# Last output projection of a hybrid decoder step: seven products of block sums in place of eight

**Trace summary.** The page is one execution under the profiler, slowest core; times in us unless marked ns, Lnnn a source line. Parts: engine busy times, 40 slices in busy tenths (PEclk is TensorE's granted clock), DMA queues, the critical chain, the costliest instruction groups (busy, mean ns, idle before and its releaser), DMA issues.

```text
span 1778.0 us, 36716 instructions
## 1 busy us (share of the span) xinstructions
PE 1730.4 (97%) x14433; PEld 1355.1 (76%) x14433; DVE 1083.8 (61%) x2347; ACT 895.7 (50%) x1369; POOL 219.0 (12%) x305
## 2 busy tenths in 40 slices
PE   6999999999999999999999999999999999999996
PEld 4888876788677867787677777887777777778885
DVE  6634636574557546774767876566766677674343
ACT  6545442453355444552335665555655556564442
POOL 1410010111011011101014202111001100011110
PEclk8999999999999999999999999999999999999998
DMA  9523322552255225542355533333223323234432
GB/s 307 153 74 96 84 54 83 167 178 78 60 166 178 72 54 172 182 152 90 111 164 175 197 95 89 89 84 106 71 79 86 83 71 82 78 101 125 116 95 101
DMA packets 270549, 204.50 MB, mean 115 GB/s; under 512 B 8116, under 2 KB 254080, under 8 KB 269136
## 3 DMA queue, kind: packets, MB, share of 16 engines
q1 hardware_dynamic: 251200, 131.71, 26.7%
q0 software_dynamic: 19232, 71.13, 11.8%
HBM read 168.05 MB, written 38.80 MB: 116 GB/s over the span
## 4 chain that ended last, share of the span: by engine, by line
PE 90%; DVE 6%; DMA 1%; ACT 1%; issue 1%; SPq 0%; POOL 0%; DVEq 0%; ACTq 0%; POOLq 0%
PE PP L609 60%; PE PP L858 8%; PE PP L638 3%; PE BS L702 3%; PE BS L512 2%; PE B L1049 2%; PE BS L762 2%; PE B L733 2%; PE B L512 1%; PE BS L1008 1%; PE PP L1142 1%; DVE W L1852 1%; PE B L784 1%; PE BS L760 1%; DVE AR L2079 1%
## 5 line engine op out<-in xcount | busy, mean ns | idle before, releaser
L609 PE MATMUL PP<-H,W 128*128 128x280 f16 (+1 forms) x8640 | 1051.8, 281 | 0.7 <-ACT AR L1563 0.7
L609 PEld LDWEIGHTS PP<-H,W 128*128 128x128 f16 x8640 | 833.5, 98 | 185.0 <-issue 20.0
L1228 ACT ACTIVATE W<-W,SCL 128x1024 f16<-128x1024 f32 x240 | 262.6, 1138 | 308.5 <-DVE SCL L1783 266.3
L1852 DVE SCALAR_TENSOR_TENSOR W<-W,SCL 128x1024 f16<-128x1024 f32 x240 | 310.6, 1304 | 132.6 <-ACT W L1228 128.0
L1217 ACT ACTIVATE wjunk<-W 128x2048 bf16<-128x2048 f32 x120 | 227.7, 1898 | 15.2 <-DMA W<-in_w_out_a 10.1
L858 PE MATMUL PP<-O,W 128*128 128x280 f16 x1536 | 189.2, 283 | 1.6 <-DVE W L1852 0.7
L858 PEld LDWEIGHTS PP<-O,W 128*128 128x128 f16 x1536 | 147.4, 98 | 41.4 <-issue 7.1
L1611 ACT ACTIVATE AR<-AR,QF 128x128 f32<-128x128 f32 x128 | 61.6, 482 | 59.7 <-DVE AR L2433 59.7
L609 PE MATMUL PP<-O,W 128*128 128x280 f16 x576 | 69.7, 282 | 0.5 <-DVE AR L2345 0.5
L2027 DVE SCALAR_TENSOR_TENSOR AR<-AR,B 128x512 f32<-128x512 f32 x32 | 23.9, 748 | 73.1 <-PE B L733 51.2
L1363 ACT COPY AR<-BS 128x512 f32<-128x512 f32 (+1 forms) x20 | 11.7, 584 | 108.6 <-PE BS L762 86.6
(11 more groups left out here) (356 smaller groups left out, 1880.1 us busy)
## 6 DMA issues: line engine op xcount, KB each, us to landing
W<-in_w_in_a SPq DMA_DIRECT2D x48, 1024.0 KB, 6.0
W<-in_w_in_b SPq DMA_DIRECT2D x32, 1024.0 KB, 6.2
out<-AR POOLq DMA_DIRECT2D x36, 512.0 KB, 4.7
AR<-in_state_gla POOLq DMA_DIRECT2D x32, 512.0 KB, 5.7
W<-in_w_out_b SPq DMA_DIRECT2D x16, 1024.0 KB, 6.0
W<-in_w_out_a SPq DMA_DIRECT2D x16, 512.0 KB, 5.3
W<-in_w_out_a SPq DMA_DIRECT2D x32, 256.0 KB, 3.9
W<-in_w_kv SPq DMA_DIRECT2D x8, 1024.0 KB, 5.9
```

The lines of the kernel that those rows point to most:

```text
L609: last = mm(PP[j % 2][:, c, 0:cols], w[:, k, :], x[:, c * cols:(c + 1) * cols], start=s_, stop=e)
L1228: A(w_parts(j % 2)[0][:, ks], W[:, j % 2, ks], ACT.Copy, scale=SCL[:, j % 4, 0:1]).then_inc(w_hi, 1)
L1852: STT(out=low[:, ks], in0=W[:, j % 2, ks], scalar=SCL[:, j % 4, 0:1], in1=high[:, ks], op0=ALU.mult, op1=ALU.subtract).then_inc(w_ready, 1)
```

**Old kernel.**

| what | value |
|---|---|
| time, median of 3 runs | 1779.07 us (1777.83 to 1780.91) |
| span of the profiled execution | 1778.0 us |
| PE busy | 1730.4 us, 97% |
| PEld busy (weight loads) | 1355.1 us, 76% |
| DVE (VectorE) busy | 1083.8 us, 61% |
| ACT (ScalarE) busy | 895.7 us, 50% |
| POOL (GpSimd) busy | 219.0 us, 12% |

**Task.**

```python
def swa_layer(x, k, v, norm_w, w_in, sinks, w_out, attend):
    h = rmsnorm(x, norm_w)
    q, gate = jnp.split(h @ w_in, [Q_WIDTH], axis=-1)
    o = attend(...).reshape(B, L, Q_WIDTH)
    return x + (o * jax.nn.silu(gate)) @ w_out
...
    return rmsnorm(x, norm_f), ...
```

**Patch.** The 16 output tiles and 16 input tiles are taken in pairs. For the twelve middle output tiles, six pairs, a pair of outputs (even and odd block row) by a pair of column halves (272 columns each) is a product of 2x2 matrices of blocks, and it is made of seven products of sums of blocks in place of eight. A product is 8 input pairs by 3 float16 products, 24 matmuls of 272 columns. The sums of activation blocks, the forms, are four per input pair; GpSimd makes them once, from O, and ScalarE and VectorE split them in place of O. The four differences of weight blocks of each pair of outputs are made by VectorE (`weight_sum`), in place in the staged weights. Products 0, 2, 3 and 5 of a pair are read out by ScalarE in the middle of their bank's accumulation (`out_snap`), GpSimd adds the residual, and VectorE adds the finished bank (`out_quarter`). The weights of a product are split up to three products ahead (`LEAD`). Loops over output tiles are written out. The first two tiles and the last two stay as they were, apart from the order of the sums and of the halves. The scales of this stage leave one more bit of room.

The core of the diff, in the order PE, ACT, DVE, POOL:

```diff
+SLOT = (0, 2, 1, 3)
+LEAD = 3
+U_PAIR = U_OUT + 2
+OUT_MM = NK + OUT_B + 2
...
+        def source(s, q):
+
+            return (quad(s, 0, 0), quad(s, 1, 0), quad(s, 0, 0), quad(s, 0, 0), quad(s, 1, 1), quad(s, 0, 1), quad(s, 1, 0))[q]
...
+        def form_sums(f, m):
+
+            a = 4 * P + m % 2 * LIVE
+            return halves(YR[:, m // 2 if f else NT, a:a + LIVE])
+
+        def form(q, m):
+
+            a, b = slice(0, HALF_B), slice(HALF_B, LIVE)
+            buf, k, cols = ((H, 2 * m, a), (H, 2 * m + 1, a), (O, 2 * m, a), (O, 2 * m, b), (O, 2 * m + 1, b), (O, 2 * m + 1, a),
+                            (H, 2 * m + 1, b))[q]
+            high, low = parts(buf, k)
+            return high[:, cols], low[:, cols]
+
+        def bank_of(q):
+
+            return (PP[1][:, 1], PP[0][:, 0], PP[1][:, 0], PP[1][:, 1], PP[1][:, 0], PP[1][:, 1], PP[0][:, 1])[q][:, 0:HALF_B]
+
+        QUARTER = ((0, 0), (1, 1), (1, 0), (0, 1))
...
+            def pair_sum(s):
+
+                pe.wait_ge(w_summed, U_PAIR + 2 * (s + 1))
+                alone(pe)
+                for e in range(2):
+                    top_half = WSUM[:].bitcast(BF16)[:, 2 * e + 1:2 * e + 2]
+                    last = mm(B3[:, 300:301], ones[:].bitcast(BF16)[:, 1:2 * P:2], top_half, start=(e == 0), stop=(e == 1))
+                last.then_inc(block_summed, 1)
...
+            def product(s, q):
+
+                g = N_PROD * s + q
+                pe.wait_ge(w_ready, 2 * U_PAIR + g + 1)
+                if q in (3, 4, 5):
+                    pe.wait_ge(snapped, 4 * s + q - 2)
+                elif s == 0 and q < 3:
+                    pe.wait_ge(pp_free[1 - q % 2], 8 + OUT_B // 2 + 1)
+                elif q == 0:
+                    pe.wait_ge(snapped, 4 * s)
+                    pe.wait_ge(out_made, 4 * s - 1)
+                elif q == 6 and s:
+                    pe.wait_ge(out_made, 4 * s)
+                w_high, w_low = product_parts(g)
+                for m in range(MID):
+                    if s == 0 and 2 <= q < 6:
+                        pe.wait_ge(h_ready, X_FORM + MID * (q // 4) + m + 1)
+                    high, low = form(q, m)
+                    for w, x, a, b in ((w_high, high, m == 0 and q in (0, 1, 2, 6), False), (w_high, low, False, False),
+                                       (w_low, high, False, m == MID - 1)):
+                        last = mm(bank_of(q), w[:, m, :], x, start=a, stop=b, skip_group_check=True)
+                last.then_inc(proj_done, 1)
+
+            def out_pair(s):
+                for q in range(N_PROD):
+                    if q == 4:
+                        if s < N_PAIR - 1:
+                            pair_sum(s + 1)
+                        else:
+                            for j in range(2):
+                                pe.wait_ge(w_summed, U_PAIR + 2 * N_PAIR + j + 1)
+                                mm(B3[:, 300 + j:301 + j], ones[:].bitcast(BF16)[:, 1:2 * P:2],
+                                   WSUM[:].bitcast(BF16)[:, 2 * j + 1:2 * j + 2], start=True, stop=True).then_inc(block_summed, 1)
+                    product(s, q)
+                    if q in (2, 3):
+                        y_rows(2 * s + q - 2)
...
-            out_tiles(0)
-            with pe.Fori(1, NK // 4 - 1) as i:
-                out_tiles(i)
+            pair(out_unit_at, (), OUT_B // 2, H, X_OUT, None, HALF_B, total_step=13, odd=True)
+            for s in range(N_PAIR):
+                out_pair(s)
...
+            def product_high(s, q):
+
+                g = N_PROD * s + q
+                if q == 0:
+                    act.wait_ge(w_step, W_STEPS * (U_PAIR + s) + 2)
+                elif q in (2, 3):
+                    act.wait_ge(w_diff_v, 4 * s + q - 1)
+                elif q in (5, 6):
+                    act.wait_ge(w_diff_v, 4 * s + q - 2)
+                if g < 2:
+                    act.wait_ge(pair_half, 3 + g)
+                elif g < 4:
+                    act.wait_ge(proj_done, NK + OUT_B + g - 1)
+                else:
+                    act.wait_ge(proj_done, OUT_MM + g - 3)
+                A(product_parts(g)[0], source(s, q), ACT.Copy, scale=SCP[:, s % 2, 0:1]).then_inc(w_hi, 1)
...
+                if n in (8, 11):
+                    pair_square(0, n // 11)
...
+            def form_high(f, m):
+                act.wait_ge(stage_step, FORM_STEP + 4 * m + 4)
+                act.wait_ge(h_ready, X_OUT + 2 * m + 2)
+                A(halves(parts(O, 2 * m + f)[0][:, 0:LIVE]), form_sums(f, m), ACT.Copy, scale=out_fix[:, 1:2]).then_inc(x_hi, 1)
+
+            def out_snap(s, n):
+
+                q = (0, 2, 3, 5)[n]
+                if n == 0:
+                    act.wait_ge(xg_ready, 2 * (s + 1))
+                act.wait_ge(proj_done, OUT_MM + N_PROD * s + q + 1)
+                A(quarter(x2, n), bank_of(q), ACT.Copy, scale=SCP[:, s % 2, 1:2]).then_inc(snapped, 1)
+
+            def prepare_ahead(s, q):
+
+                s, q = s + (q + LEAD) // N_PROD, (q + LEAD) % N_PROD
+                if s < N_PAIR:
+                    product_high(s, q)
+                elif q < 3:
+                    end_high(q % 2, 1 - q // 2)
...
+            product_high(0, 0)
+            product_high(0, 1)
+            for m in range(MID):
+                form_high(0, m)
+                if m == 4:
+                    product_high(0, 2)
+            for n in range(2):
+                act.wait_ge(pp_free[n], 8 + OUT_B // 2 + 1)
+                out_keep(n)
+            for m in range(MID):
+                form_high(1, m)
+                if m == 0:
+                    out_snap(0, 0)
+                elif m == 1:
+                    prepare_ahead(0, 0)
+                elif m == 3:
+                    prepare_ahead(0, 1)
+
+            def out_pair(s):
+                for q in range(N_PROD):
+                    if q == 0 and s:
+                        act.wait_ge(out_made, 4 * s - 1)
+                        out_keep(2 * s)
+                    if q in (1, 3, 4, 6) and not (s == 0 and q == 1):
+                        out_snap(s, (0, 0, 0, 1, 2, 0, 3)[q])
+                    if not (s == 0 and q < 2):
+                        prepare_ahead(s, q)
+                    if q == 0 and s:
+                        act.wait_ge(out_made, 4 * s)
+                        out_keep(2 * s + 1)
+                    if q in (1, 2):
+                        if s < N_PAIR - 1:
+                            pair_square(s + 1, q - 1)
+                        else:
+                            end_square(q - 1)
...
+            def pair_scale(s):
+
+                dve.wait_ge(block_summed, U_PAIR + s + 1)
+                t = Tally(w_step, W_STEPS * (U_PAIR + s))
+                scale_of(SCP[:, s % 2, 0:1], B3[:, 300:301], step[:, 0, 0:1], t, step[:, 1, 0:1], room=HALF_STEP)
+                t.link(dve, TS(SCP[:, s % 2, 1:2], undo[:, 0, 1:2], step[:, 1, 0:1], None, ALU.mult))
...
+            def product_low(s, q):
+
+                g = N_PROD * s + q
+                high, low = product_parts(g)
+                dve.wait_ge(w_hi, 2 * U_PAIR + g + 1)
+                STT(out=low, in0=source(s, q), scalar=SCP[:, s % 2, 0:1], in1=high, op0=ALU.mult, op1=ALU.subtract).then_inc(w_ready, 1)
...
+            def weight_sum(s, n):
+
+                dve.wait_ge(w_ready, 2 * U_PAIR + N_PROD * s + (1, 3, 3, 3)[n])
+                dve.wait_ge(w_diff_v, 4 * s + n) if s or n else None
+                a, b, out = ((quad(s, 0, 1), quad(s, 0, 0), quad(s, 0, 0)), (quad(s, 1, 1), quad(s, 0, 0), quad(s, 0, 0)),
+                             (quad(s, 1, 1), quad(s, 0, 1), quad(s, 0, 1)), (quad(s, 1, 0), quad(s, 0, 0), quad(s, 1, 0)))[n]
+                TT(out, a, b, ALU.subtract).then_inc(w_diff_v, 1)
+
+            def prepare_ahead(s, q):
+
+                s, q = s + (q + LEAD) // N_PROD, (q + LEAD) % N_PROD
+                if s < N_PAIR:
+                    if 2 <= q < 6:
+                        weight_sum(s, q - 2)
+                    product_low(s, q)
+                elif q < 3:
+                    end_low(q % 2, 1 - q // 2)
+
+            def form_low(f, m):
+                dve.wait_ge(x_hi, X_FORM + MID * f + m + 1)
+                high, low = parts(O, 2 * m + f)
+                STT(out=halves(low[:, 0:LIVE]), in0=form_sums(f, m), scalar=out_fix[:, 1:2], in1=halves(high[:, 0:LIVE]), op0=ALU.mult,
+                    op1=ALU.subtract).then_inc(h_ready, 1)
...
+            def out_quarter(s, n):
+
+                q, r = ((1, 0), (4, 2), (5, 1), (6, 3))[n]
+                dve.wait_ge(proj_done, OUT_MM + N_PROD * s + q + 1)
+                dve.wait_ge(snap_x, 4 * s + r + 1)
+                if n == 2:
+                    dve.wait_ge(snapped, 4 * s + 4)
+                bank = (PP[0][:, 0], PP[1][:, 0], PP[1][:, 1], PP[0][:, 1])[n][:, 0:HALF_B]
+                STT(out=quarter(x2, r), in0=bank, scalar=SCP[:, s % 2, 1:2], in1=quarter(x2, r), op0=ALU.mult,
```

(127 more changed lines are left out.)

294 lines of the change are left out of this document (147 added, 147 removed).

**Predicted.** TensorE sets the stage's end; saved matmuls (16.7 us) are mostly offset by VectorE in steady pairs and GpSimd's sums in the first pair. 18.5 lost - 8 regained + 1 of clock = about 11 us slower: 1790 us, range 1781 to 1800.

**After the run.** The kernel now needs 1.8% more time.

| | before | after |
|---|---|---|
| time, median (lowest to highest) | 1779.94 us, 4 runs (1777.83 to 1780.91) | 1811.02 us, 4 runs (1808.24 to 1811.93) |
| span of the profiled execution | 1778.0 us | 1810.4 us (its time: 1811.93 us) |
| PE busy | 1730.4 us | 1726.4 us |
| DVE busy | 1083.8 us | 1163.3 us |
| ACT busy | 895.7 us | 935.4 us |

The ratio is 1.0175, with a 95% interval of 1.0161 to 1.019: the kernel is about 31 us slower, and the time lies outside the predicted range of 1781 to 1800 us.

A forecast was written before the change was run, and what follows sets the result against it.

The forecast's parts named there:

- the two places and the direction: Steady pairs gain less than 2.8 us, first pair loses 18 to 19 us; about 11 us slower, chance of slower 0.90.
- a pair gains about 1.3 us, five pairs give back 7 to 9 us: Steady pairs: about 22 us on VectorE's side against 20.6 us of TensorE, where a pair before cost 23.4 us.
- the sum: Whole change: 18.5 - 8 + 1 = about 11 us slower.
- 17.5 us of work for a pair and 3.6 us of waits for ScalarE: Steady pairs: VectorE's work about 17.5 us, plus three waits for a ScalarE rounding, 3.6 us and more; about 22 us.
- six sets of sums take 18 us: First pair: GpSimd's third set of sums starts at about 1593.8; four adds of 0.7 us a set, ending at 1612.
- the first pair loses 18 to 19 us: First pair of products: ends at about 1637 instead of 1618.4, lost on the critical path.
- the 42 that I had for it: Length of the first pair: 23.4 us before, plus the predicted loss of 18 to 19 us.
- where I had 3: First pair: GpSimd's sums end at 1612 and product 2 at about 1615.
- where I had 22: Rest of first pair: from product 2's end at about 1615, through tiles, forms and differences, to about 1637.
- Put at nothing: the paired projection: Stage before the first products: predicted difference 0, ending at 1595.0 as before.
- a slower clock may add 1 or 2 us: First pair: a slower TensorE clock after the stall adds 1 or 2 us; counted as 1 in the sum.

The follow-up runs named there:

- the best order found: Changed kernel reordered at the start and in steady pairs, five form buffers, two forms split inside the paired projection: 1792.22 us, ratio 1.008.
- another order of about the same time: Reordered kernel with three more moves of read-outs, differences and a snapshot: 1794.82 us, ratio 1.0091; with sums on 16 columns 1788.57 us.
- a better order of the steady pairs: Changed kernel with differences one step ahead, ScalarE's squares in steps 0 and 1, row copies under the wait for the scale: 1799.45 us.

**Why the prediction was right in direction and too small.**

**The main cause.** The change takes 2.8 us of matmuls out of each pair of output tiles, 16.7 us in all, and puts work on VectorE and GpSimd for which TensorE then waits. The kernel became 31 us slower. Of that, 26.8 us were lost in the first pair of products, which took 50.2 us instead of 23.4: its first products wait behind GpSimd's sums of activation blocks and their splits on ScalarE and VectorE. The other five pairs gained nothing: 118.5 us in all instead of 116.9. What each part of the work costs shows in two stretches, the one from the start of the paired projection to the end of the first pair, and the five pairs behind it:

| kernel | start to end of first pair, us | five pairs, us |
|---|---|---|
| before | 45.8 | 116.9 |
| after the change | 74.5 | 118.5 |
| with GpSimd's sums of activation blocks on 16 of 272 columns | 63.7 | 118.5 |
| with VectorE's differences of weights on 8 of 128 columns | 71.5 | 108.5 |
| with GpSimd's adds of squares and residual on 16 columns | 74.1 | 113.8 |
| all the work, in the best order found | 64.1 | 111.9 |

So GpSimd's sums cost 10.8 us at the start, VectorE's differences 10.0 us in the five pairs, and the order of the engines' queues 10.4 and 6.6 us. These shares overlap and do not add up: in another order of about the same time, cutting the sums gave 6.3 us more. In whole times, the kernel took 17.5 us more than before with the sums cut and 14.4 more with the differences cut, in place of 31; 1.9 and 2.9 us of these gains are an earlier start of the paired projection, which the cuts don't touch.

**Right: the two places and the direction.** I had predicted that the first pair is paced by GpSimd's sums, with TensorE idle, and that the steady pairs lose most of their gain to VectorE. Both are what the trace shows: TensorE stands 15.5 us before product 0, then 4.7 us before product 3 and 2.3 us before the sum of the next weights. Moving the read-out of the first two tiles, which ends the long wait, ahead of the splits did not help (1814.85 us): the next products then waited for what stands behind the same sums, as predicted. But the sums are not all of it: with them cut the wait of 15.5 us fell to 8.8, not to nothing; the splits, roundings and differences in the same queues hold the rest.

**Wrong: "a pair gains about 1.3 us, five pairs give back 7 to 9 us".** They lost 1.6 us; this is the largest error, about 9.6 of the 21 us by which the sum fell short. I had taken VectorE's chain as the pace, 17.5 us of work for a pair and 3.6 us of waits for ScalarE. The work came to 19.7 us of every 24 (82.1 us busy in 100) and the waits to 4.5 (18.8 in 100). The durations that I used came from a kernel where GpSimd was busy 3.8 us of 25. VectorE's differences took 1.69 to 1.83 us and its low halves 1.37, where alone they take 1.22 and 1.28, because VectorE's instructions with two inputs in SBUF and GpSimd's adds wait for each other to end. With GpSimd's adds cut to 16 columns they were back at 1.22 and 1.28 us and VectorE's work at 17.2 us a pair, but its waits for ScalarE rose to 5.7 and the pair only fell to 23.1 us. So the turns account for 0.9 us a pair. The rest is the chain between the engines, which I had counted too short: ScalarE waits 21.6 us in 100 for VectorE's differences before it can round, takes the squares of the next weights, 1.9 us each, behind that, and TensorE waits 1.3 to 2.3 us a pair for their sum:

```profile
1684.24 1.89 ACT L1800 ACTIVATE wjunk<-W 128x2048 bf16<-128x2048 f32 x1
1686.04 0.19 ACT L1800 ACTIVATION_READ_ACCUMULATOR wjunk<-W 128x1 f32 x1
```

```profile
1686.37 0.19 PE L706 MATMUL B<-WSUM,ones 128*128 128x1 bf16 x2 [2.32 <-ACT wjunk L1800]
1686.74 7.39 PE L1223 MATMUL PP<-O,W 128*128 128x272 f16 x48 [0.18 <-DVE W L2819]
```

These are the timelines of ScalarE and of TensorE after the change: the wait ends when the square's accumulator has been read, and the 48 matmuls behind it take 7.39 us, at a lower clock, where 5.72 is the time at the full one. A pair is then 20.6 us of TensorE's work, 1.9 of waiting for the sum (7.5 us in four pairs), 0.35 in two small waits, and 0.8 of clock (1.67 in every second pair): 23.7 of the 24.0 measured. The clock is not a cause of its own here: pairs whose 48 matmuls took 5.72 us lasted 23.9 us, the others 24.0 to 24.3, because the next wait is shorter. With the differences cut, the wait for the sum was 0.2 us (0.9 in 90) and the pair 22.0.

**Mis-sized: "six sets of sums take 18 us", "the first pair loses 18 to 19 us".** I had scaled the add to 0.7 us for 272 columns (24 of them would be 16.8 us, not 18). Alone the add takes 0.75 to 0.76 us. But the six sets took 22.9 us, from 1597.2 (1593.8 expected, for the paired projection ended 3.6 us later) to 1620.1, without a wait between them, because beside VectorE an add takes 1.12 to 1.74 us. That is 4.9 of the 8 us by which the first pair came out longer than the 42 that I had for it; product 2 ended 4.5 us behind the last sum where I had 3, and the rest of the pair took 24.2 us where I had 22. Starting the sums earlier, with five buffers, made a set cost 4.0 to 5.3 us as long as VectorE was at work.

**Put at nothing: the paired projection.** I had let it run as before. It took 24.3 us instead of 22.4, with its splits on VectorE at 966 ns instead of 781; with GpSimd's sums cut they were back at 781 ns and it took 23.4, so the sums account for 0.9 of the 1.9 us, and the rest stays open. It also began 1.7 us later, at 1574.3. In the variants this start moved between 1569.4 and 1574.8, though their code is the same up to it, so the 1.7 us need no cause in the change.

**Right in size: "a slower clock may add 1 or 2 us".** Products 0 and 1 took 7.88 us instead of 5.72, product 3 5.62 instead of 2.94, products 4 and 5 7.39 instead of 5.72: 6.5 us of TensorE's time. With it the first pair adds up: 20.6 us of work, 15.5 + 4.7 + 2.3 of waits and 6.5 of clock make 49.6 of 50.2. But most of the 6.5 us only filled waits. With TensorE kept at work through most of the long wait, products 0 and 1 took 7.39 us and product 3 still started 15.9 us after product 0. Product 4 started 8.8 us after product 3 whether product 3 took 5.62 us, 4.40 (with GpSimd's adds of squares and residual cut) or 2.95 (with its sums cut). Only the 1.7 us of products 4 and 5 can have delayed the kernel. I had no working behind the 1 or 2 us, so that they fit is luck.

**Could a better order have made it pay?** Not that I found. The best one took 1792.2 us, ratio 1.008 (1.0063 to 1.0096). Its paired projection took 3.1 us more than before and its first pair 38.5 us, 15.1 more; its five further pairs took 111.9 us, 5.0 less, with VectorE busy 81.6 of 90 us. With GpSimd's adds of squares and residual cut down as well it stayed 6 us behind, in a single run. Whether the differences or the sums could be made elsewhere (earlier, or ahead of the kernel's last stage) wasn't tried, and stays open.

**What to carry to other kernels.**

Products of sums save matmuls and buy them with elementwise work; before they are tried, add up the vector engines' new work for the same stretch, and add what two engines cost each other, not only each one's time alone. Count the start of the stage by itself: what the first pair needs before it can begin is on the critical path in full, and one such start can cost more than all the later pairs can give. Compare variants stage by stage: the whole times of single runs here carry up to 5 us of a start that moved by itself. When the releaser of a long wait is moved and nothing is gained, the next thing in the queue was the cause: take the suspect's work away (here by cutting columns) before reordering around it.

**What the runs showed of the hardware.**

VectorE's instructions with two operands in SBUF and GpSimd's adds did not share anything by halves: one waited until the other's instruction was over. A difference took 2.37 us instead of 1.21 behind an add of 544 columns, and an add of 16 columns took 1.25 us instead of 0.21 behind a low half of 1.28 us. VectorE's read-outs of PSUM (487 ns with GpSimd at work, 488 without) kept their time. For a mixture of both this means that small GpSimd instructions suffer most in proportion, and that GpSimd's work, 36.1 us in 90, cost VectorE about a tenth of its time (81.6 us busy in 90, and 72.1 with its adds of squares and residual cut to 16 columns).

The Trainium skill says on its page "SBUF — State Buffer", in the section "SBUF: two separate sides", that the port pair of VectorE and GpSimd is "an **exclusive lock**, not a bandwidth split". The trace agrees: 0.21 us became 1.25, with the end 0.1 us behind that of VectorE's instruction.

TensorE's clock came back at 1.2 GHz after waits that were not long. After 15.5 us of waiting the first matmuls ran at a granted clock of 0.50 (1614.1 to 1618.0 us); with 120 extra small matmuls in that wait, 10.8 us of steady work at 1.00 and a wait of 2.5 us were followed by 4 us at 0.65 on average; after 2.3 us of waiting in a steady pair 48 matmuls took 7.39 us instead of 5.72, while after 1.3 and 1.6 us in other pairs no such loss is seen. The length of the wait alone did not decide it: with GpSimd's adds of squares and residual cut, 48 matmuls took 7.39 us behind a wait of 1.59 us, and in a better order of the steady pairs 5.72 us behind waits of 1.86 to 2.17. So a wait cost TensorE up to 2.7 us of its own time on top (product 3 behind a wait of 4.7 us, 5.62 us for 2.94), but not the kernel as much: product 4 started 8.8 us after product 3 in that run and also where product 3 took 2.95 us.
